# A decoder layer on eight cores: split sums over tokens, one ring of six cache pages, keys multiplied by GpSimd

## The chip, the cores and the metric

The kernel runs on all eight cores of one Trainium2 chip. Every core reads the whole set of weights and does its own share of the work; the cores exchange nothing. The metric is the device time of one execution, in microseconds (us), of the slowest core. Three runs of the kernel before gave 839.67, 860.76 and 851.78 us, with a median of 851.78 us.

## The reference

One layer of a hybrid decoder, in 32-bit floats, for a prompt of 512 tokens and for 8 sample sequences with one new token each and 4096 cached positions in pages of 128.

```python
z = rmsnorm(h, g_mix) @ w_in                      # D_MODEL 2048 -> q | k | v | u | v_g, 1024 each
# prompt and sample: differential attention, 8 heads of 2 x 64, ALiBi
s1 = q[..., :64] @ k[..., :64] + bias; s2 = q[..., 64:] @ k[..., 64:] + bias
w = softmax(s1) - lam * softmax(s2)
o = rmsnorm(w @ v, g_sub) * (1 - lam_init)
# sample only: k_all, v_all = past pages of the cache (k_pool[page_table]) and the new row
u = gelu(z_u); gv = rmsnorm(gelu(z_g), g_v)
sg = u * (tril(W_s) @ gv + b)                     # within chunks of 128 positions, 8 groups
h = h + concat(o, sg) @ w_out
h = h + square(relu(rmsnorm(h, g_ffn) @ w_up)) @ w_down     # 2048 -> 8192 -> 2048
h = h + (p @ w_proj) * sigmoid(rmsnorm(h, g_ple) @ w_ple_gate)
y = rmsnorm(h, g_final)
```

The outputs are y for prompt and samples, the new rows of k and v, and the new rows of the gate's input.

## The kernel before, in words

A core owns 64 prompt tokens and one sample sequence with its 32 pages of keys and 32 pages of values. A weight matrix comes in slabs of 128 partitions x 2048 floats (1 MB each), which SyncE's queue loads into twelve places (slots); a load waits until the slab that held the place is used up, and the queue is worked in order. The stages on TensorE are, in order:

- **Queries and u**, 16 units: `unit` multiplies one slab with the chunk's 129 columns, in 16 steps.
- **Keys**, 8 heads: `keys` on TensorE multiplies all 514 columns. Weights and inputs are split: ScalarE copies them to the reduced format fp32r (`split_key_hi`, L1138), VectorE subtracts this from the original (`split_key_lo`, L1506), and TensorE adds three products (L813). After each head TensorE does `scores` (L841) of the head before and `turn_weights` (L852) of the one before that. The latter waits for `join` on VectorE (L1558, L1562).
- **Gates**, 8 units of 129 columns (`E_GV`), with the scores of the last head and the last two `turn_weights` between them.
- **Sums over tokens**, 16 groups (`sum_inputs`, L872): the attention weights of the own tokens, `wt` (512 columns), times the inputs of all tokens, x_keys, in four slabs. Each group is four products of 128 x 512 in plain 32-bit floats. VectorE takes each result out (`sums_out`, L1668).
- **Values**, 8 units of 130 columns on these sums (L795 with `xv`).
- **Wide products** (L1069): 160 slabs for output projection, MLP up and down, and gate. Each slab is split in two pieces (ScalarE L1266, VectorE L1747), and TensorE adds three products.

**The past of the sample** runs beside this. GpSimd issues the loads of the pages, 512 KB each, by an indirect DMA (`fetch`, L706), in the order of the list `FETCHES`: 32 of keys, then 32 of values. The first six wait for all of GpSimd's own sums and for the last but one unit of u. A key page is worked by VectorE alone: `score` multiplies it with the query in place (L1578) and reduces it (L1580). In heads 0 to 7 of the keys VectorE works 1, 3, 4, 3, 4, 3, 4 and 3 pages, and the last seven in the gates. A place is loaded again once its page is used (`k_used`, `v_used`). There are six places for keys, and for values six more, in the space that the splits of the wide products take later. The loads of these six wait for the end of the keys stage. After the last page VectorE scales and adds the bias (L1585, L1591), TensorE turns and spreads the maximum (L777, L864), VectorE subtracts it (L1607) and ScalarE takes the exponential. `weigh` (L895) then multiplies a pair of value pages with the probabilities: four products on quarters of the array. The 16 pairs stand behind the groups of the sums, from the fifth group on, four pairs for each three groups.

**Order of the weight loads** around the change, on SyncE's queue: the slabs of the keys, of the gates, four of x_keys (X0 to X3), then those of the values (V0 to V7) with the first six wide ones (OUT0 to OUT5) between them. X0 to X3 take the places that the third, fifth, sixth and seventh gate unit leave. V1 takes X0's, V2 X1's, V3 X2's, V4 X3's. OUT0 takes space that the last scores and the sample's scores leave, OUT1 to OUT3 the places of the pages, OUT4 that of `wt`.

## Time and profile before

| what | value |
|---|---|
| median of 3 runs (lowest, highest) | 851.78 us (839.67, 860.76) |
| the profiled execution: time | 829.48 us |
| its span on the slowest core, core 0 | 827.7 us |
| spans of the eight cores | 815.5 to 827.7 us |
| busy: TensorE / VectorE / ScalarE / GpSimd | 783.0 / 595.9 / 425.7 / 124.4 us |
| moved by DMA in all, mean rate | 257.68 MB, 311 GB/s |
| granted TensorE clock, mean of core 0 | 0.993 |

The span runs from the first to the last instruction of a core. A matmul's record overlaps the next, so that TensorE shows as busy where it is at a fraction of its pace; the starts of its instructions tell more than its busy share. The stages of core 0 end at about 79 us (queries and u), 183 us (keys), 215 us (gates), 294 us (sums over tokens) and 325 us (values). The wide products fill the rest.

### The profile page before, as it was taken

The page shows a single profiled execution, that of the slowest core. Times are in us where ns is not written, and L with a number is a line of the kernel's source. Part 1 is how long each engine was busy: PE and PEld are TensorE (multiplying, and loading weights), DVE is VectorE, ACT ScalarE, POOL GpSimd, SP SyncE. Part 2 cuts the span into 40 slices and gives each one's busy share as a digit, 9 for nine tenths or more (in the row PEclk, how much of TensorE's full clock was granted, in tenths as well). Part 3 has the DMA queues.
Part 4 walks back from the last instruction along what each step waited for, and adds up shares of the span by engine and source line. Part 5 has one row for each costly group of instructions (what it writes and reads, how often), then busy time and mean ns, then how long its engine had stood idle before and what let it go on. Part 6 is the DMA issues. An engine that isn't in the chain of part 4 may idle for free.

```text
span 827.7 us, 10721 instructions; the slowest of 8 cores (815.5 to 827.7 us)
## 1 busy us (share of the span) xinstructions
PE 783.0 (95%) x4269; PEld 522.8 (63%) x4269; DVE 595.9 (72%) x687; ACT 425.7 (51%) x520; POOL 124.4 (15%) x114
## 2 busy tenths in 40 slices
PE   6999999999999999999998999999999998999985
PEld 6989999999633488565554555555545554554543
DVE  3457789899412135999886888888778777787796
ACT  2333121202201022788885676777666666666775
POOL 2155332243334000000110111101000000000000
PEclk9999999999999999999999999999999999999998
DMA  8999976669999989999999999999999999999981
GB/s 237 344 310 342 315 257 203 204 212 323 336 314 323 335 257 341 319 340 340 346 345 322 344 340 341 336 344 338 340 342 341 334 342 345 340 337 339 344 307 33
DMA packets 41398, 257.68 MB, mean 311 GB/s; under 512 B 5006, under 2 KB 5134, under 8 KB 15106
## 3 DMA queue, kind: packets, MB, share of 16 engines
q1 hardware_dynamic: 31716, 222.47, 79.5%
q0 software_dynamic: 9632, 34.52, 13.5%
q8 instruction: 34, 0.56, 0.3%
q14 instruction: 16, 0.13, 0.1%
HBM read 255.90 MB, written 1.07 MB: 310 GB/s over the span
## 4 chain that ended last, share of the span: by engine, by line
DMA 40%; PE 36%; DVE 15%; ACT 4%; issue 4%; SPq 1%; POOL 0%; ACTq 0%; DVEq 0%
DMA weight_slot<-wide 18%; DMA weight_slot_sums<-wide 16%; PE acc L1069 15%; PE acc L795 10%; PE acc L872 5%; DVE w_lo L1747 4%; PE acc L813 4%; DMA weight_slot<-w_in 3%; DVE page L1578 3%; DMA page<-cache_v,rows 3%; DVE s_raw L1580 2%; ACT w_hi L1266 2%; DVE w_lo_more L1747 2%; PE ps_n L895 1%; ACT w_hi_more L1266 1%
## 5 line engine op out<-in xcount | busy, mean ns | idle before, releaser
L1747 DVE TENSOR_TENSOR w_lo<-weight_slot,w_hi 128x1024 fp32r<-128x1024 f32 x94 | 112.7, 1221 | 34.6 <-ACT w_hi L1266 33.8
L1266 ACT ACTIVATE w_hi<-weight_slot 128x1024 fp32r<-128x1024 f32 x94 | 97.1, 1055 | 55.8 <-DMA weight_slot<-wide 51.8
L1069 PE MATMUL acc<-w_hi,in_hi 128*65 128x512 f32 x288 | 115.3, 400 | 8.9 <-DVE w_lo L1747 7.7
L1069 PE MATMUL acc<-w_hi,in_lo 128*65 128x512 f32 x288 | 113.6, 395 | 0.0
L1069 PE MATMUL acc<-w_lo,in_hi 128*65 128x512 f32 x288 | 113.3, 393 | 0.0
L1069 PE MATMUL acc<-w_hi,hid_hi 128*65 128x512 f32 x192 | 78.5, 409 | 9.5 <-DVE w_lo L1747 9.2
L1069 PE MATMUL acc<-w_hi,hid_lo 128*65 128x512 f32 x192 | 75.6, 394 | 0.0
L1069 PE MATMUL acc<-w_lo,hid_hi 128*65 128x512 f32 x192 | 75.6, 394 | 0.0
L795 PE MATMUL acc<-x_chunk,weight_slot 128*128 128x129 f32 x544 | 64.7, 279 | 8.9 <-DVE x_chunk L1423 5.2
L795 PEld LDWEIGHTS acc<-x_chunk,weight_slot 128*128 128x128 f32 x544 | 63.3, 195 | 10.3 <-DVE x_chunk L1423 5.4
L1069 PEld LDWEIGHTS acc<-w_hi,in_hi 128*65 128x65 f32 x288 | 39.1, 136 | 43.8 <-DVE w_lo L1747 16.7
L758 POOL TENSOR_TENSOR relu_sq<-relu 65x512 f32<-65x512 f32 x16 | 22.2, 1388 | 278.8 <-ACT relu L1353 278.8
L1747 DVE TENSOR_TENSOR w_lo<-weight_slot_pages,w_hi 128x1024 fp32r<-128x1024 f32 x45 | 54.1, 1221 | 9.7 <-ACT w_hi L1266 9.3
L1069 PEld LDWEIGHTS acc<-w_hi,in_lo 128*65 128x65 f32 x288 | 39.0, 135 | 27.6 <-issue 0.2
L1266 ACT ACTIVATE w_hi<-weight_slot_pages 128x1024 fp32r<-128x1024 f32 x45 | 46.8, 1055 | 17.9 <-DMA weight_slot_pages<-wide 14.1
L1069 PEld LDWEIGHTS acc<-w_lo,in_hi 128*65 128x65 f32 x288 | 39.1, 136 | 22.4
L1668 DVE TENSOR_SCALAR xv<-acc,gains 128x512 f32<-128x512 f32 x16 | 12.0, 752 | 57.1 <-PE acc L872 54.4
L813 PE MATMUL acc<-x_hi,w_hi 128*128 128x258 f32 (+1 forms) x256 | 52.4, 286 | 0.0
L813 PE MATMUL acc<-x_lo,w_hi 128*128 128x258 f32 (+1 forms) x256 | 51.6, 283 | 0.0
L813 PE MATMUL acc<-x_hi,w_lo 128*128 128x258 f32 (+1 forms) x256 | 51.5, 282 | 0.0
L706 POOL DMA_INDIRECT page<-cache_k,rows x32 | 40.0, 1251 | 74.4 <-DVE s_raw L1580 72.0
L1069 PEld LDWEIGHTS acc<-w_hi,hid_hi 128*65 128x65 f32 x192 | 26.0, 135 | 38.7 <-DVE w_lo L1747 18.8
(295 smaller groups left out, 1533.7 us busy)
## 6 DMA issues: line engine op xcount, KB each, us to landing
weight_slot<-wide SPq DMA_DIRECT2D x63, 1024.0 KB, 18.0
weight_slot_pages<-wide SPq DMA_DIRECT2D x30, 1024.0 KB, 17.1
weight_slot<-w_in SPq DMA_DIRECT2D x27, 1024.0 KB, 11.4
weight_slot_dead<-wide SPq DMA_DIRECT2D x22, 1024.0 KB
weight_slot_sums<-wide SPq DMA_DIRECT2D x22, 1024.0 KB
weight_slot_keys<-wide SPq DMA_DIRECT2D x21, 1024.0 KB
weight_slot_mix<-w_in SPq DMA_DIRECT2D x7, 1024.0 KB
x_rest<-x_rest SPq DMA_DIRECT2D x4, 770.0 KB, 12.7
```

What stands on the lines that cost most here:

```text
L706: pool.indirect_dma_start(out=page_at(kind, g), out_offset=None, in_=t_in["cache_k" if kind == PAGE_K else "cache_v"], in_offset=bass.Indi ...
L758: pool.tensor_tensor(relu_sq[:, j % 2, :], relu[:, j % 2, :], relu[:, j % 2, :], ALU.mult).then_inc(relu_squared, 1)
L795: ins = pe.matmul(acc[:, bank, 0:cols], w[:, k, :], moving(k), start=(k == 0), stop=(k == KT - 1))
L813: ins = pe.matmul(acc[:, bank, 0:b - a], w[:, m % W_RING, at], x[:, k, a:b], start=(k == 0 and w is w_hi and x is x_hi), stop=(k == KT - 1 ...
L872: ins = pe.matmul(acc[:, bank, :], x[:, c, ft % SLAB_K * P:(ft % SLAB_K + 1) * P], wt[:, c, :, :].rearrange("p h n -> p (h n)"), start=(c ...
L895: ins = pe.matmul(ps_n[TILE * j:TILE * (j + 1), :], probs[:, g:g + 2, :].rearrange("p g c -> p (g c)"), page_at(PAGE_V, page_j)[:, i * BAN ...
L1069: ins = pe.matmul(acc[0:TO, bank, :], x[:, t, :], w[:, k * BANK:(k + 1) * BANK], start=(m == FIRST_PIECE[e] and k == 0 and ins is None), s ...
L1266: act.activation(wide_hi(m), slot[slot_of(s)][:, at:at + PIECE], ACT.Copy).then_inc(whi_done, 1)
L1578: dve.tensor_tensor(keys_in, keys_in, q_all[:, :], ALU.mult).then_inc(k_times_q, 1)
L1580: dve.tensor_reduce(s_raw[:, g, :], keys_in.rearrange("p (c d) -> p c d", d=HD), AX.X, ALU.add).then_inc(k_used, 1)
L1668: dve.tensor_scalar(xv[:, ft * XV + TO:ft * XV + TO + SEQ], bank, gains[:, G_MIX + ft:G_MIX + ft + 1], None, ALU.mult).then_inc(acc_left, 1)
L1747: dve.tensor_tensor(wide_lo(m), slot[slot_of(s)][:, at:at + PIECE], wide_hi(m).bitcast(F32), ALU.subtract).then_inc(wlo_done, 1)
```

## The change

Four things are changed at once.

1. **Sums over tokens** take split operands. ScalarE copies `wt` and, in eight pieces of 128 x 1024, x_keys to fp32r (`weights_hi`, `input_hi`); VectorE subtracts (`weights_lo`, `input_lo`); TensorE adds three products in place of one in plain floats. The pieces have a ring of two. A slab of x_keys is free for the next load once its second piece is split, not once its groups are multiplied.
2. **One ring of six pages** serves keys and values; the six more places are gone, and their space holds the split pieces.
3. **GpSimd multiplies every second page of keys** from the fourth page on, 15 of 32 (`times_query`), behind the fetch of the page three later in the list. VectorE only reduces them. In heads 0 to 7 VectorE now works 2, 4, 4, 4, 4, 4, 4 and 6 pages, and none in the gates.
4. **The softmax of the past** is moved into the first three gates, and the weighing of the value pages begins behind the fifth gate: two pairs, then one behind each of the next three, then one behind each of the first eleven groups of the sums.

The loads of OUT0 and OUT3 stand earlier in SyncE's order, and the first wide pieces wait for the end of the sums, no longer for the last value page.

```diff
-RING, MORE = 6, 6
+RING = 6
...
+    return [(kind, g, n % RING) for n, (kind, g) in enumerate(order)]
...
+GATES_BEFORE = 10
+POOLED = tuple(range(3, NPG, 2))
+TIMES_BEHIND = {FETCHES[g + 3][:2]: g for g in POOLED}
...
+X_PIECES, X_RING = KT // PIECE_K, 2
...
+PAGES_IN_HEAD = (2, 4, 4, 4, 4, 4, 4, 6)
+PAIRS_IN_GATES = (0, 0, 0, 0, 2, 1, 1, 1)
+PAIRS_IN_SUMS = (1, 1, 1, 1, 1, 1, 1, 1, 1, 1, 1, 0, 0, 0, 0, 0)
...
+                elif X0 <= held < V0:
+                    sp.wait_ge(xk_lo_done, 2 * (held - X0 + 1))
...
-            for s in range(K0, V0 + 3):
+            for s in range(K0, V0 + 2):
                 slab(s)
             slab(OUT0)
+            slab(V0 + 2)
             slab(V0 + 3)
             slab(OUT0 + 1)
             slab(OUT0 + 2)
+            slab(OUT0 + 3)
             slab(V0 + 4)
-            slab(OUT0 + 3)
...
+            def times_query(g):
+                pool.wait_ge(page_in[page_place(PAGE_K, g)], page_landed(PAGE_K, g))
+                pool.wait_ge(q_all_ready, 2)
+                keys_in = page_at(PAGE_K, g)
+                pool.tensor_tensor(keys_in, keys_in, q_all[:, :], ALU.mult).then_inc(k_times_pool, 1)
...
                 fetch(kind, g)
+                if (kind, g) in TIMES_BEHIND:
+                    times_query(TIMES_BEHIND[kind, g])
...
             def sum_inputs(ft):
                 bank = take_banks(E_X + ft)[0]
-                x = take_slab(X0 + ft // SLAB_K)
+                n, at = ft // PIECE_K, ft % PIECE_K * P
+                pe.wait_ge(xk_lo_done, n + 1)
                 for c in range(SEQ // P):
-                    ins = pe.matmul(acc[:, bank, :], x[:, c, ft % SLAB_K * P:(ft % SLAB_K + 1) * P],
-                                    wt[:, c, :, :].rearrange("p h n -> p (h n)"),
-                                    start=(c == 0), stop=(c == SEQ // P - 1))
+                    for x, w in ((xk_hi, wt_hi), (xk_hi, wt_lo), (xk_lo, wt_hi)):
+                        ins = pe.matmul(acc[:, bank, :], x[:, n % X_RING, c, at:at + P], w[:, c, :],
+                                        start=(c == 0 and x is xk_hi and w is wt_hi),
+                                        stop=(c == SEQ // P - 1 and x is xk_lo))
...
+                if g == 1:
+                    turn_max()
+                if g == 2:
+                    spread_max()
+                weigh_pairs(PAIRS_IN_GATES[g])
+
+            pe.wait_ge(wt_lo_done, 1)
             for ft in range(KT):
                 sum_inputs(ft)
...
+                weigh_pairs(PAIRS_IN_SUMS[ft])
...
+            def weights_hi():
+                act.wait_ge(wt_ready, H)
+                act.wait_ge(group_done, E_GV)
+                act.activation(wt_hi[:, :, :], wt[:, :, :, :].rearrange("p c h n -> p c (h n)"), ACT.Copy
+                               ).then_inc(wt_hi_done, 1)
+            def input_hi(n):
+                act.wait_ge(slab_in[slot_of(X0 + n // 2)], landed(X0 + n // 2))
+                if n >= X_RING:
+                    act.wait_ge(group_done, E_X + PIECE_K * (n - X_RING + 1))
+                act.activation(xk_hi[:, n % X_RING, :, :], x_piece(n), ACT.Copy).then_inc(xk_hi_done, 1)
...
+            def weights_lo():
+                dve.wait_ge(wt_hi_done, 1)
+                dve.tensor_tensor(wt_lo[:, :, :], wt[:, :, :, :].rearrange("p c h n -> p c (h n)"),
+                                  wt_hi[:, :, :].bitcast(F32), ALU.subtract).then_inc(wt_lo_done, 1)
+            def input_lo(n):
+                dve.wait_ge(xk_hi_done, n + 1)
+                dve.tensor_tensor(xk_lo[:, n % X_RING, :, :], x_piece(n), xk_hi[:, n % X_RING, :, :].bitcast(F32),
+                                  ALU.subtract).then_inc(xk_lo_done, 1)
...
                 keys_in = page_at(PAGE_K, g)
+                if g in POOLED:
+                    dve.wait_ge(k_times_pool, POOLED.index(g) + 1)
+                else:
+                    dve.wait_ge(page_in[page_place(PAGE_K, g)], page_landed(PAGE_K, g))
...
-                score_pages((3 if h % 2 == 0 else 2) if h >= 1 else 1)
+                score_pages(PAGES_IN_HEAD[h] - PAGES_IN_HEAD[h] // 2)
                 keys(h)
```

## Rows read from the trace of the kernel before

**Rows 1.** The page: rate of the DMA in 40 slices of 20.7 us

```profile
GB/s 237 344 310 342 315 257 203 204 212 323 336 314 323 335 257 341 319 340 340 346 345 322 344 340 341 336 344 338 340 342 341 334 342 345 340 337 339 344 307 33
```

**Rows 2.** Stages of core 0: stretch, length, busy times, clock, DMA share, GB/s

```profile
79.00:200.00 121.00, 120.31 (x972) 115.98 (x971) 107.03 (x149) 26.94 (x49) 45.90 (x41) 1.00 0.78 253
200.00:215.00 15.00, 15.00 (x136) 14.98 (x135) 9.47 (x14) 1.98 (x9) 4.04 (x5) 1.00 0.99 317
215.00:294.00 79.00, 76.92 (x293) 29.93 (x291) 20.32 (x44) 8.97 (x14) 23.38 (x25) 1.00 0.98 323
600.00:800.00 200.00, 188.08 (x791) 103.18 (x790) 157.44 (x146) 134.91 (x145) 0.00 (x0) 1.00 1.00 340
```

**Rows 3.** Chain that ended last, in order of time: start, length, what

```profile
78.79 23.17 PE acc L813 x192
101.97 0.86 PE ps_s L841 x2
...
119.44 1.05 ACT w_hi L1138
...
132.48 1.05 ACT w_hi L1138
...
147.92 1.06 ACT w_hi L1138
...
160.97 1.06 ACT w_hi L1138
...
200.64 14.29 PE acc L795 x128
...
234.16 3.63 PE acc L872 x8
237.79 1.00 PE ps_n L895 x8
...
270.65 22.36 DMA page<-cache_v,rows
...
337.67 21.05 PE acc L1069 x90
...
473.73 17.14 DMA weight_slot<-wide
```

**Rows 4.** Timeline of VectorE in one head of the keys stage

```profile
149.00 1.23 DVE L1506 TENSOR_TENSOR w_lo<-weight_slot,w_hi 128x1024 fp32r<-128x1024 f32 x1 [1.28 <-ACT w_hi L1138]
...
150.94 1.22 DVE L1578 TENSOR_TENSOR page<-page,q_all 128x1024 f32<-128x1024 f32 x1
152.19 1.22 DVE L1580 TENSOR_REDUCE s_raw<-page 128x16 f32<-128x1024 f32 x1
153.32 0.41 DVE L1568 TENSOR_TENSOR wt<-ps_t,rstd_key 128x256 f32<-128x256 f32 x1
```

**Rows 5.** Timeline of TensorE, between heads 2 and 3

```profile
115.07 0.61 PE L852 MATMUL ps_t<-mix_w,pr 128*128 128x128 f32 x4
```

**Rows 6.** Timeline of VectorE: its `join` in head 2, then two splits

```profile
111.13 0.29 DVE L1562 TENSOR_SCALAR mix_w<-lam_sel,row_r 128x128 f32<-128x128 f32 x1
...
37.55 0.70 DVE L1417 TENSOR_TENSOR x_lo<-x_chunk,x_hi 128x516 fp32r<-128x516 f32 x1
...
45.83 2.32 DVE L1478 TENSOR_TENSOR diag<-ident,q_t 128x1024 f32<-128x1024 f32 x1
50.52 1.38 DVE L1417 TENSOR_TENSOR x_lo<-x_chunk,x_hi 128x516 fp32r<-128x516 f32 x1
```

**Rows 7.** Timeline of GpSimd: one addition three times, a squaring, two fetches

```profile
35.04 0.86 POOL L719 TENSOR_TENSOR x_sq<-x_sq 128x385 f32<-128x385 f32 x1
...
47.14 1.73 POOL L719 TENSOR_TENSOR x_sq<-x_sq 128x385 f32<-128x385 f32 x1
...
48.95 2.40 POOL L719 TENSOR_TENSOR x_sq<-x_sq 128x385 f32<-128x385 f32 x1
...
385.36 1.12 POOL L758 TENSOR_TENSOR relu_sq<-relu 65x512 f32<-65x512 f32 x1 [113.78 <-ACT relu L1353]
...
101.28 1.67 POOL L706 DMA_INDIRECT page<-cache_k,rows  x1 [3.92 <-DVE s_raw L1580]
118.85 0.93 POOL L706 DMA_INDIRECT page<-cache_k,rows  x1 [0.71 <-DVE s_raw L1580]
```

**Rows 8.** Waits of SyncE's queue: total us, times, longest us

```profile
SPq L611 <- PE acc L872: 65.9, 4, 19.1
```

More of the change, by code:

```diff
@@ L142, in page_fetches @@
     order += [(PAGE_V, g) for g in range(NPG)]
-    fetches, turn_of_six = [], 0
-    for kind, g in order:
-        if kind == PAGE_V and g % (RING + MORE) < MORE:
-            place = RING + g % (RING + MORE)
-        else:
-            place = turn_of_six % RING
-            turn_of_six += 1
-        fetches.append((kind, g, place))
-    return fetches
+    return [(kind, g, n % RING) for n, (kind, g) in enumerate(order)]
 FETCHES = page_fetches()
@@ L265, in wide_bank @@
     return e if e < OUTS else e % 2 * 2
-WEIGH_FROM = 4
-def weighed(ft):
-    return 2 * (4 * (ft - WEIGH_FROM + 1) // 3) if ft >= WEIGH_FROM else 0
-assert weighed(KT - 1) == NPG
+PAGES_IN_HEAD = (2, 4, 4, 4, 4, 4, 4, 6)
+PAIRS_IN_GATES = (0, 0, 0, 0, 2, 1, 1, 1)
+PAIRS_IN_SUMS = (1, 1, 1, 1, 1, 1, 1, 1, 1, 1, 1, 0, 0, 0, 0, 0)
+assert 2 * (sum(PAIRS_IN_GATES) + sum(PAIRS_IN_SUMS)) == NPG
 MIX_PARTS = ((H, H + G // 2), (H + G // 2, KT), (0, H))
@@ L365, in build_layer @@
         page = r_pages.tensor("page", [P, RING, H * QK])
+        wt_lo = r_pages.again().tensor("wt_lo", [P, SEQ // P, H * OWN], F32R)
         wt = r_pages.tensor("wt", [P, SEQ // P, H, OWN])
@@ L381, in build_layer @@
         q_all = h_early.tensor("q_all", [P, H * QK])
-        mx_map = h_early.again()
         sc = h_early.tensor("sc", [P, SEQ])
@@ L562, in page_at, with x_piece @@
         def page_at(kind, g):
-            place = page_place(kind, g)
-            return page[:, place, :] if place < RING else page_more[:, place - RING, :]
+            return page[:, page_place(kind, g), :]
         def half(i):
             return slice(i * HALF_K, (i + 1) * HALF_K)
+        def x_piece(n):
+            columns = slot[slot_of(X0 + n // 2)][:, :].rearrange("p (c n) -> p c n", n=BANK)
+            return columns[:, :, n % 2 * PIECE_K * P:(n % 2 + 1) * PIECE_K * P]
         PART_K = KT // X_PARTS
@@ L899, in weigh, with weigh_pairs @@
                 ins.then_inc(v_used, 2)
+            weighed = 0
+            def weigh_pairs(n):
+                nonlocal weighed
+                for _ in range(n):
+                    weigh(weighed)
+                    weighed += 2
             pe.wait_ge(ones_set, 1)
@@ L945, in _ @@
                     turn_weights(H - 1)
-            turn_max()
-            pe.wait_ge(wt_ready, H)
+                if g == 1:
[4 more added lines that the diff above has]
+            pe.wait_ge(wt_lo_done, 1)
             for ft in range(KT):
                 sum_inputs(ft)
-                if ft == 0:
-                    spread_max()
-                for g in range(weighed(ft - 1), weighed(ft), 2):
-                    weigh(g)
+                weigh_pairs(PAIRS_IN_SUMS[ft])
                 i, f = ft // SLAB_K, ft % SLAB_K
@@ L1656, in _ @@
                     weights_out(H - 1)
-                score_pages(2 if g < 2 else 1)
-                if g == G - 2:
+                if g < 0:
+                    score_pages(2)
+                if g == 0:
                     score_pages(NPG)
                     softmax_max()
-            softmax_max_all()
+                if g == 1:
+                    softmax_max_all()
+                if g == 2:
+                    softmax_shift()
+                if g == 5:
+                    weights_lo()
+                if g == 6:
+                    input_lo(0)
+                if g == 7:
+                    input_lo(1)
             dve.wait_ge(own_kept, H)
@@ L1692, in _ @@
                 sums_out(ft)
+                if ft % 2 == 1 and ft // 2 + X_RING < X_PIECES:
+                    input_lo(ft // 2 + X_RING)
                 if ft == 4:
```

77 lines of the change are left out of this document (39 added, 38 removed).

## The prediction

> **What bounds the kernel now.** I read the DMA rate over the whole span first. From about 310 us on it lies near 340 GB/s, and in the chain of waits the wide stage is a row of slab loads: it ends when the bytes are in [rows 1, 3]. Whatever is won or lost before 325 us (the end of the values) counts only as far as it moves that stream. So the second view is the table of stages. In the keys stage the DMA carries 253 GB/s, at a share of 0.78: there is room. In the sums over tokens it carries 323 GB/s at 0.98, though TensorE is the engine that works without pause: there is almost none [rows 2]. Third, the paces inside the stages. A head of the keys costs TensorE 23.17 / 2 = 11.6 us of products, 0.86 of scores and 0.8 for turning the weights, 13.3 us. VectorE's heads follow each other at 13.0 and 15.4 us in turn (119.44, 132.48, 147.92, 160.97), 14.2 on average [rows 3]. It falls behind TensorE by 0.9 us a head, but has a slack: its join of head 2 was at 111.1 and TensorE's turn of that head began at 115.07, 3.6 us after the join's end [rows 5, 6]. So the keys stage goes at TensorE's pace, just so.
>
> **The change part by part.** Times are of the profiled execution: span 827.7, time 829.5.
>
> *Keys: VectorE's work.* A page costs VectorE 1.25 us for the multiplication and 1.13 for the reduction, from start to start [rows 4]. The head of 13.0 us had three pages, 7.1 us. Now every head from 2 to 6 has four, of which two are only reduced: 4 x 1.13 + 2 x 1.25 = 7.0 us. Taken alone, this gives 13.0 us in every head, below TensorE's 13.3, with the seven pages of the gates done as well.
>
> *Keys: GpSimd's price.* No row shows GpSimd multiplying a page. The addition of 385 columns took 0.86 us, the squaring of 512 took 1.12: about 2.2 us for 1024. But the same addition of 385 took 1.73 and 2.40 us where VectorE ran a two-operand instruction on SBUF beside it, and VectorE's subtraction of 516 took 1.38 us in place of 0.70, its 1024 columns 2.32 in place of 1.23 [rows 4, 6, 7]. The loss is each time about what the other one had left: they take turns. The Trainium skill, "SBUF — State Buffer", section "Who interferes with whom", says so: a VectorE instruction with two SBUF inputs and a GpSimd one that reads SBUF exclude each other, and the second waits for the whole of the first. The trace agrees (0.86 against 1.73 and 2.40 us), and by that rule the change gets back little of what it moves to GpSimd.
>
> In each head VectorE has four such instructions, two splits and two multiplications, 4.8 us, and GpSimd now has two, 4.4 us. Where do they fall? GpSimd starts a fetch when VectorE has reduced the even page, needs 0.93 to 1.67 us for it [rows 7], and then multiplies. After the first half of a head this is just when VectorE comes to its second split (reduction 1.13, taking out the weights 0.34): one waits for the other, and if the split goes first, the multiplication behind it waits. I take 1.9 us. After the second half VectorE reads PSUM and then idles 1.3 us for ScalarE [rows 4], which covers all but about 0.5. Sum 2.4 us a head. The bounds are nothing (all behind reductions) and 4.4. VectorE's head becomes 15.4 us, 2.1 more than TensorE's. Over heads 2 to 7 that is 12.6 us, less the slack of 3.6: **the keys stage ends 9 us later**, at 192. What is late then is `join`, for which TensorE waits before each turn. Queued behind GpSimd's multiplications are the fetches, 1 us each; four fetches and two multiplications make 9 us of a head's 15.4, so GpSimd keeps up.
>
> *Gates.* The last head has six pages, so the scores of head 7, behind gate 0, wait for VectorE about 2.5 us. Five pairs are weighed here at 1.00 us [rows 3], +5; the turn and spread of the maximum, +0.4. Before, the gates ended at 215; now at 183 + 9 + 32 + 8 = 232. The 2 us splitting of the weights (twice 1.05 on ScalarE, twice 1.2 on VectorE [rows 3, 4]) and the pieces of X0 lie beside gates 5 to 7, where VectorE has nothing else: nothing. If X0 were late they would come onto the path.
>
> *Sums over tokens.* A group takes 3.63 us now [rows 3]. A product of 512 columns in the reduced format took 21.05 / 90 = 0.234 us, so twelve take 2.8 us. That row has 65 columns of weights; in the keys, with 128, 192 products of 258 columns took 0.121 us each [rows 3], so twelve of 512 lie between 2.8 and 2.9. **Saved: 16 x 0.83 = 13.3 us.** The pieces cost ScalarE 8 x 1.05 and VectorE 8 x 1.2 us, beside TensorE's 5.6 us for two groups: nothing. Five pairs fewer stand here: -5.
>
> *The ring of six.* This is where the gain meets its floor. Now the values' third load of places begins only when the first two pairs are weighed, behind gate 4. Gate 4 starts at 192 + 4 x 3.6 [rows 3] + 2.5 + 2.7 for scores, turns and maximum = 212, and two pairs are done at 217.5. From there 26 pages (0.524 MB each, 13.6 MB) and with them eight slabs (X1 to X3, V0 to V3, OUT0; 8.4 MB) have to come: 22.0 MB at 323 to 335 GB/s [rows 1, 2] are 66 to 68 us. The fetches have no precedence: a page issued at 270.65 among slabs took 22.36 us [rows 3], and only three pairs are in flight. So the last pages land at about 284. Then come one pair, five groups (14 us) and the small products (2.5): **the values start at 302 to 304, before at 294.** TensorE alone would have been there at 232 + 79 - 13.3 - 5 = 293. So of the 18 us taken out, pages give back some 10 as waits behind the first groups. If fewer of the eight slabs get ahead (V2 and V3 are asked for late), it is 2 x 3.1 us less: 296.
>
> *SyncE's order.* A slab of x_keys is free about four groups earlier; the queue waited 65.9 us there [rows 8]. This keeps the DMA busy, but the rate of 323 GB/s says that there were only some 4 us to win. OUT4 still waits for the end of the sums, V5 for V0: a few us of pause remain at that end.
>
> *What reaches the end.* The values and the start of the wide stage are as before, so all is 9 us later on TensorE. Counted in bytes: eight pages more are in by the end of the keys (4.2 MB, 12 us of DMA), but that stage is 9 us longer at 253 GB/s, of which a quarter is idle, and in the first four gates nothing but slabs can be loaded, one for each gate, with some 6 us idle. That comes to +5 to +10. Sum: 829.5 + 9 = 838.5, **1.011 of before, 861 us on the median of 851.8.** I put 860.
>
> **The rivals.**
>
> *No turns taken (gain of nothing to 1.5%).* GpSimd's multiplications fall behind reductions. Then the keys end at 182 or 183, the gates at 223, the floor of the pages gives 207 + 67 + 17.5 = 291.5: -2.5 us, 849. If pages also come ahead of the slabs, the 12 us of DMA from the keys stage count in full: 839. For it: VectorE's reductions are 4.5 us of each head. Against it: the order of fetch and multiplication is tied to VectorE's own, and the rows show long losses wherever both had two operands.
>
> *The other side, slower by more than 2%.* VectorE's head decides. If each fetch takes 1.67 us rather than 0.93, the multiplication comes later in both halves, meets the first split of the next head after the idle time, and the cost is 3.4 to 3.9 us a head: 16.7 us a head, 6 x 3.4 - 3.6 = 17 us at the end of the keys, 870 us with the rest as above. It decides from a loss of 3.4 us a head on.
>
> *The three products are not faster with 128 columns of weights.* Then a group would stay at 3.6 us, and of the 13 us that stand in the sums again some 10 fill the waits for pages: 3 us more than forecast, 863. The keys, with such weights, leave at most 0.1 us a group for it; I give it no chance of its own.
>
> **How the numbers follow.** Turns as worked out, 852 to 867 us: 0.50. None taken, 845 to 852: 0.22. None, and pages ahead of the slabs, 833 to 845: 0.10. Loss over 3.4 us a head, 867 to 880: 0.18. This kernel's measurement tells about 2% from no change (its own three runs lie 2.5% apart), so 834.7 and 868.8 us are the bounds. Above them: the last case and the upper edge of the first, 0.26. Below: most of a half of the third with the scatter of the median, 0.08. Within: 0.66. Range 838 to 880: it leaves out the lower half of the third case and the scatter above the last.
>
> **What would show it.** The split of TensorE's heads: 15.4 us apart where I am right, 13.3 for the first rival, over 16.5 for the second. GpSimd's multiplication in rows of 2.2 us where alone and up to 3.4 where it waits; VectorE's splits of 1.23 us at up to 3.4. A group of the sums at 2.8 us. TensorE's waits for value pages of some 10 us in all behind gate 4 and the first groups. The start of the values near 303. I am wrong if the keys end before 185, if `weigh` waits less than 4 us, or if the wide stage does not run at DMA pace and gives TensorE's earlier or later start back.

## The result: 3.4% slower

The changed kernel took 872.67 us (median of four runs, 866.27 to 877.19), the kernel before 845.72 us beside it (837.8 to 860.76). The ratio is **1.034, 95% interval 1.027 to 1.042**. Comparisons leave out executions in which one half of the chip was disturbed; where too few are left, no interval is given. The profiled execution took 866.27 us, with a span of 864.5 us on core 5; that is 36.8 us over the span before. Some 8 of these 36.8 us are not the change's: the trace of the kernel before comes from another session, in which it took 829.48 us, and the ratio compares 866.27 and 868.59 us with 839.67 and 837.8 us, 28.7 us apart.

The page of the changed kernel: busy time, the clock and the DMA rate in 40 slices of 21.6 us, and the chain of waits.

```profile
PE 788.2 (91%) x4333; PEld 541.2 (63%) x4333; DVE 610.4 (71%) x681; ACT 433.3 (50%) x528; POOL 169.6 (20%) x129
...
PEclk9999989999978989999999999999999999999998
...
GB/s 236 339 314 336 289 238 195 217 200 320 219 333 263 305 188 164 325 315 337 342 333 324 329 342 336 339 338 338 341 339 331 343 341 333 340 344 332 334 341 52
...
DMA 35%; PE 30%; DVE 16%; ACT 5%; issue 4%; POOL 1%; ACTq 0%; DVEq 0%
```

The digits of the clock now fall to 7 and 8 in the keys stage and the sums, and the rate shows holes between 216 and 346 us that [rows 1] don't have. From 346 us on it is as before. The stages tell the same (first instruction of each on TensorE; core 5 after, core 0 before, and the mean of the eight cores of each):

| | before, core 0 | after, core 5 | before, mean | after, mean |
|---|---|---|---|---|
| gates start | 183.0 | 199.0 | 182.9 | 200.0 |
| sums start | 214.9 | 241.5 | 214.9 | 244.5 |
| values start | 294.1 | 329.2 | 292.2 | 326.7 |
| wide products start | 325.9 | 360.9 | 323.9 | 358.3 |
| wide products, start to end | 501.8 | 503.6 | 498.9 | 502.3 |

On the two slowest cores, then, the keys lose 16.0 us, the gates 10.7, the sums 8.4 and the wide products 1.8, and the values win 0.1: 36.8 in all. The wide products give nothing of the delay back. In the twelve profiles of the experiments they took 494 to 504 us from their start (mean of the cores), whether that was early or late. They took 494 to 498 us in e1 to e4, 498 to 499 in e5 to e8 and 502 to 504 in e9 to e12: their length goes with the session and not with their start (e6 and e7, in one session, start them at 356.6 and 339.7 and need 498.1 and 498.6). So the start of the values is what to look at in every experiment.

**The keys: turns.** The timeline of VectorE in the changed kernel (start, duration, engine, line, operation):

```profile
124.64 0.42 DVE L1575 TENSOR_TENSOR k_t<-acc,rstd 128x258 f32<-128x258 f32 x1
124.97 0.42 DVE L1576 TENSOR_TENSOR k_t<-acc,rstd 128x256 f32<-128x256 f32 x1
126.66 1.65 DVE L1545 TENSOR_TENSOR w_lo<-weight_slot,w_hi 128x1024 fp32r<-128x1024 f32 x1 [1.27 <-ACT w_hi L1162]
...
130.28 2.34 DVE L1622 TENSOR_REDUCE s_raw<-page 128x16 f32<-128x1024 f32 x2
132.54 0.41 DVE L1607 TENSOR_TENSOR wt<-ps_t,rstd_key 128x256 f32<-128x256 f32 x1
132.87 3.35 DVE L1545 TENSOR_TENSOR w_lo<-weight_slot,w_hi 128x1024 fp32r<-128x1024 f32 x1
...
136.33 0.29 DVE L1601 TENSOR_SCALAR mix_w<-lam_sel,row_r 128x128 f32<-128x128 f32 x1
```

The same stretch on GpSimd:

```profile
124.83 2.39 POOL L723 TENSOR_TENSOR page<-page,q_all 128x1024 f32<-128x1024 f32 x1
127.38 1.78 POOL L712 DMA_INDIRECT page<-cache_k,rows  x1 [0.16 <-issue]
131.77 0.94 POOL L712 DMA_INDIRECT page<-cache_k,rows  x1 [2.61 <-DVE s_raw L1622]
132.73 2.40 POOL L723 TENSOR_TENSOR page<-page,q_all 128x1024 f32<-128x1024 f32 x1
135.29 1.78 POOL L712 DMA_INDIRECT page<-cache_k,rows  x1 [0.16 <-issue]
```

GpSimd's multiplications end at 127.22 and 135.13. VectorE's splits, 1.23 us in [rows 4], end at 128.31 and 136.22: each time 1.09 us after the multiplication, wherever they had started. The loss is 0.42 + 2.12 = 2.5 us a head. The join (L1601) stands right behind the long split, and joins follow each other at exactly the forecast's 15.4 us (120.92, 136.33, 151.74, 167.12, 182.53).

**The sums: pages.** The waits of the changed kernel (who waited for whom: us in all, times, longest), of those that TensorE has for value pages:

```profile
PEld ps_n L911 <- issue: 24.1, 14, 10.8
PE ps_n L911 <- DMA page<-cache_v,rows: 19.1, 5, 10.4
```

The chain of waits between 240 and 315 us (start, duration, what):

```profile
239.20 24.38 DMA page<-cache_v,rows
...
263.71 1.76 PE ps_n L911 x8
265.47 3.87 PE acc L888 x12
...
274.62 1.92 POOL page L712
...
276.82 10.06 DMA page<-cache_v,rows
...
294.58 14.12 DMA page<-cache_v,rows
...
308.84 1.93 PE ps_n L911 x8
```

48.6 us of this stretch are loads of value pages, and for the last part of each TensorE has nothing else to do. The last pair is weighed at 308.8; in the forecast it was 284.

### The profile page after: what moved, and what is told of

It is laid out like the page before. It is cut to its first block, busy times and chain, and to the rows that moved or that the text cites. A ratio compares the mean times of both kernels' runs of the same rounds, so it can differ in the third digit from the quotient of the medians.

```text
span 864.5 us, 10885 instructions; the slowest of 8 cores (851.0 to 864.5 us)
## 1 busy us (share of the span) xinstructions
PE 788.2 (91%) x4333; PEld 541.2 (63%) x4333; DVE 610.4 (71%) x681; ACT 433.3 (50%) x528; POOL 169.6 (20%) x129
## 4 chain that ended last, share of the span: by engine, by line
DMA 35%; PE 30%; DVE 16%; ACT 5%; issue 4%; POOL 1%; ACTq 0%; DVEq 0%
DMA weight_slot_sums<-wide 21%; PE acc L1093 18%; DMA page<-cache_v,rows 6%; PE acc L810 6%; DMA weight_slot_keys<-wide 4%; DVE w_lo L1810 3%; DVE s_raw L1622 3%; PE acc L888 3%; DVE page L1620 3%; DVE w_lo L1545 3%; DMA weight_slot<-wide 2%; DVE w_lo_more L1810 2%; ACT w_hi L1305 2%; DMA page<-cache_k,rows 1%; POOL page L712 1%
## 5 line engine op out<-in xcount | busy, mean ns | idle before, releaser
L1093 PE MATMUL acc<-w_hi,in_hi 128*65 128x512 f32 x288 | 115.7, 402 | 10.4 <-DVE w_lo L1810 9.1
L1305 ACT ACTIVATE w_hi<-weight_slot_pages 128x1024 fp32r<-128x1024 f32 x45 | 46.8, 1055 | 17.4 <-DMA weight_slot_pages<-wide 13.5
L712 POOL DMA_INDIRECT page<-cache_v,rows x32 | 37.7, 1178 | 61.1 <-PE ps_n L911 54.4
```

What stands on the lines that cost most here:

```text
L712: pool.indirect_dma_start(out=page_at(kind, g), out_offset=None, in_=t_in["cache_k" if kind == PAGE_K else "cache_v"], in_offset=bass.Indi ...
L1093: ins = pe.matmul(acc[0:TO, bank, :], x[:, t, :], w[:, k * BANK:(k + 1) * BANK], start=(m == FIRST_PIECE[e] and k == 0 and ins is None), s ...
L1305: act.activation(wide_hi(m), slot[slot_of(s)][:, at:at + PIECE], ACT.Copy).then_inc(whi_done, 1)
```

## The experiments

"Starts" below are the means over eight cores for the start of the gates / the sums / the values, in us, as in the table: 182.9 / 214.9 / 292.2 before, 200.0 / 244.5 / 326.7 after. Each ratio is against the kernel before in the same session. There were three such sessions, e1 to e4, e5 to e8 and e9 to e12, and ratios are best compared inside one: e8, the changed kernel with unused work, has 1.042 where the changed kernel itself has 1.034 in a fourth. A letter in an expectation names the theory that is stated beside it; A in e1, e2 and e4 is that GpSimd and VectorE take turns and that this makes the keys late.

### Who makes the keys late

**e1_vector_multiplies.** The changed kernel, but VectorE multiplies all pages:

```diff
-POOLED = tuple(range(3, NPG, 2))
+POOLED = ()
```

> The kernel after, with one part undone: VectorE multiplies all 32 pages of keys, GpSimd none; pages per head, ring of six and the rest stay. Theory A (VectorE and GpSimd take turns on SBUF, so GpSimd gives back 2.5 us a head of the 2.5 us it takes off): a head of VectorE costs 13.0 + 2 x 1.25 = 15.5 us, as after (15.4); the keys end at 197 to 201 us (after: 199), the total is within 0.6% of after. Rival B (GpSimd does relieve VectorE, and the longer keys stage is the seven pages that were moved from the gates into the heads): heads of 17 to 18 us, keys end at 206 or later, total 1% above after.

Measured: 858.52 us (857.58 to 862.25), ratio 1.0357 [1.0327, 1.0387]; starts 196.2 / 242.1 / 323.5. VectorE in this kernel:

```profile
147.39 1.28 DVE L1545 TENSOR_TENSOR w_lo<-weight_slot,w_hi 128x1024 fp32r<-128x1024 f32 x1
...
148.78 0.28 DVE L1601 TENSOR_SCALAR mix_w<-lam_sel,row_r 128x128 f32<-128x128 f32 x1
148.98 1.22 DVE L1620 TENSOR_TENSOR page<-page,q_all 128x1024 f32<-128x1024 f32 x1
```

The split is short again, but the joins are still 15.4 us apart (117.91, 133.35, 148.78). Two multiplications more, 2.5 us, and two turns less, 2.5 us: what GpSimd takes off VectorE it takes away again by standing in its way. Moving fifteen multiplications was worth nothing. The first join is at 117.91, though, against 120.92 with GpSimd: a second cost of turns, before the stretch that the forecast counted. So the keys end at 196.2, a little before the expected 197 to 201 and 3.8 us before those of the changed kernel.

**e2_gpsimd_alone.** The kernel before, with GpSimd's multiplication of every second page and nothing else of the change:

```diff
+POOLED = tuple(range(3, NPG, 2))
+TIMES_BEHIND = {FETCHES[g + 3][:2]: g for g in POOLED}
...
+                if (kind, g) in TIMES_BEHIND:
+                    times_query(TIMES_BEHIND[kind, g])
```

> The kernel before, with one part of the change: GpSimd multiplies every second page of keys from the fourth on; pages per head, rings, sums and softmax as before. Theory A: VectorE is relieved of 1.25 us for each of 1.7 pages a head and loses 2.5 us to turns, so its heads become 14.6 us on average in place of 14.2; the joins of heads 2 to 7 come later and TensorE waits 2 to 6 us in all; keys end at 185 to 189 us (before: 183), total 0 to 0.8% above before. Rival B: VectorE's heads shrink to 12.5 us, keys end at 182, total the same as before or up to 0.3% below.

Measured: 845.12 us (833.15 to 856.79), no interval; two of the four runs took 836.24 and 833.15 us beside 829.01, about 0.5 to 0.9% more. Starts 188.8 / 220.2 / 297.5; splits of up to 2.79 us. Taking work off VectorE alone makes the kernel a little slower, as A says. With the old distribution of pages over the heads the keys lose 5.9 us; the new distribution without GpSimd lost 13.3 (e1), and both together lose 17.1.

**e4_in_step.** The changed kernel, with GpSimd's multiplication placed where VectorE reduces: it waits for VectorE's own multiplication of an earlier page, two reductions of which are then ahead.

```diff
-TIMES_BEHIND = {FETCHES[g + 3][:2]: g for g in POOLED}
+TIMES_BEHIND = {FETCHES[g + 2][:2]: g for g in POOLED[1:]}
...
+                pool.wait_ge(k_times_q, sum(n not in POOLED for n in range(g - 2)))
...
+            times_query(POOLED[0])
```

> The kernel after, with the start of GpSimd's multiplications moved alone: each waits until VectorE has multiplied the even page of a half head and then runs beside VectorE's two reductions, which have one operand each; the fetch behind it waits instead. Theory A: VectorE's heads are 13.0 us, TensorE's 13.3, its splits take 1.23 us throughout; keys end at 184 to 187 us (after: 199), and all that follows is 12 to 15 us earlier; total 1.2 to 1.8% below after, still above before by 1.5 to 2%. Rival B (GpSimd's and VectorE's instructions do not exclude each other, the delay is in the hand-over or the page loads): heads stay at 15.4 us, keys end at 197 or later, total as after.

Measured: 844.36 us (836.62 to 875.62), ratio **1.0186 [1.0112, 1.0260]**; starts 187.0 / 226.6 / 304.9. The ratio rests on two runs, 839.38 and 849.34 us; the two shortest, 836.62 and 839.38 us, are 0.9 and 1.3% over 829.01. VectorE, and below it GpSimd:

```profile
143.56 2.35 DVE L1624 TENSOR_REDUCE s_raw<-page 128x16 f32<-128x1024 f32 x2
145.83 0.41 DVE L1609 TENSOR_TENSOR wt<-ps_t,rstd_key 128x256 f32<-128x256 f32 x1
146.16 1.21 DVE L1547 TENSOR_TENSOR w_lo<-weight_slot,w_hi 128x1024 fp32r<-128x1024 f32 x1
```

```profile
143.70 2.42 POOL L724 TENSOR_TENSOR page<-page,q_all 128x1024 f32<-128x1024 f32 x1 [1.29 <-DVE page L1622]
```

The multiplication now runs from 143.70 to 146.12, wholly beside two reductions and a read of PSUM, and neither engine pays: splits of 1.21 to 1.33 us (one of 3.35 in head 1), joins 12.8 us apart. This settles A: the new distribution needs GpSimd's help (13.3 us late without it, 4.1 with it), and the turns take that help away. The same work at another moment gives back 13 us at the end of the keys, 22 at the start of the values (12 to 15 were expected of all that follows), and 1.5 of the 3.4%; against e1, in its own session, it is 1.7 points.

### What the sums are worth, and what holds them

**e3_plain_sums.** The changed kernel with the sums in plain floats as before, the slab given free at its groups' end:

```diff
-                elif X0 <= held < V0:
-                    sp.wait_ge(xk_lo_done, 2 * (held - X0 + 1))
...
-                    for x, w in ((xk_hi, wt_hi), (xk_hi, wt_lo), (xk_lo, wt_hi)):
...
+                    ins = pe.matmul(acc[:, bank, :], x[:, c, ft % SLAB_K * P:(ft % SLAB_K + 1) * P],
...
```

> The kernel after, with one part undone: the sums over tokens as one product of plain floats, a slab of x_keys free when its groups are multiplied. Theory A (what the three products save is spent on waits for value pages and at a clock that falls in the waits): of the 13 us that come back on TensorE a good half fill waits, the values start 3 to 8 us later than after (329), total 0.4 to 1% above after. Rival C (the splits and the early release of the slabs of x_keys, which brings a burst of slabs ahead of the pages, are themselves what costs): the burst is gone, pages come earlier, the values start at or before 329, total at or below after.

Measured: 867.89 us (863.64 to 868.83), ratio 1.0478 [1.0450, 1.0505]; starts 198.5 / 246.1 / 331.0. The three products save TensorE 16 x 0.83 = 13.3 us, and in the changed kernel the values start only 4.3 us earlier than here. But this run undoes two things at once, the products and the early release of the slabs. The run that differs from it by the products alone is e5, below: values 10.8 us earlier there (320.2 against 331.0), ratio 1.0350 against 1.0478. So most of the 13.3 us reach the values, and in these profiles the early release takes more than half of them back.

**e7_in_step_plain.** e4 with these plain sums (both edits above).

> The kernel with GpSimd's multiplications in step with VectorE's reductions, and with the sums as one product of plain floats. Against the run in step with three products (1.019 of before, values start at 299 to 309 on the cores looked at) it prices the three products without the long keys stage. If the waits for pages take most of the 13 us here too: values start 3 to 8 us later, total 1.022 to 1.028 of before. If the saving is on the path in full: 12 to 14 us later, 1.034 of before.

Measured: 846.23 us in the profiled execution, no interval; starts 186.8 / 226.7 / 308.0. The last pair of pages is weighed at 287.8 (mean over cores), in e4 at 287.4. With groups 0.83 us longer, eleven of them ahead of that pair, it did not come later, so that only the last five groups, with no pair behind them, keep their gain: 3.1 us here, against 5 x 0.83 = 4.2. As in e3, though, the slabs are held here too. Against e9, which differs by the products alone, the last pair stands 61.1 us behind the start of the sums here and 57.2 there: of the 9.1 us that eleven groups save, 3.9 arrive and the waits for pages take the rest.

**e6_three_pairs.** The changed kernel with one pair more in the gates:

```diff
-PAIRS_IN_GATES = (0, 0, 0, 0, 2, 1, 1, 1)
-PAIRS_IN_SUMS = (1, 1, 1, 1, 1, 1, 1, 1, 1, 1, 1, 0, 0, 0, 0, 0)
+PAIRS_IN_GATES = (0, 0, 0, 0, 3, 1, 1, 1)
+PAIRS_IN_SUMS = (0, 1, 1, 1, 1, 1, 1, 1, 1, 1, 1, 0, 0, 0, 0, 0)
```

> The kernel after, with three pairs weighed behind gate 4 in place of two, and none behind group 0; the other pairs stay. All six places are then asked for again some 4 us earlier, before the slabs X2 and X3. Theory F (the ring of six starts its second round too late and its pages land behind a burst of slabs): the long wait behind group 0 is shorter by 4 to 6 us, values start 4 to 6 us earlier than after, total 0.4 to 0.8% below. Rival E (bytes): the same pages are waited for behind group 1 for as long, no change over 2 us.

Measured: 864.03 us (860.11 to 866.35), ratio 1.0390 [1.0336, 1.0444]; starts 199.1 / 254.0 / 324.9. The wait moved from the sums (70.9 us in place of 82.2) into the gates (55.0 in place of 44.4). Giving the places free sooner gains little, since TensorE mostly stands in front of the same loads, only earlier: the values start 1.8 us before those of the changed kernel, where theory F wanted 4 to 6. All eight cores of this profile had a lowered clock (see below); against the cores of the changed kernel and of e8 that had it too it is 3.7 and 4.5 us, so F is not ruled out.

### The slabs among the pages

The ring's second round of value pages (V6 to V9) is asked for at 226.3 us on core 5. SyncE's queue, whose issues follow, lets five slabs of 1 MB go in the ten microseconds from 232:

```profile
232.17 0.33 SPq L619 DMA_DIRECT2D weight_slot_sums<-x_keys  x1
235.44 0.33 SPq L619 DMA_DIRECT2D weight_slot<-x_keys  x1
240.20 1.79 SPq L619 DMA_DIRECT2D weight_slot<-w_in  x2
242.12 0.50 SPq L619 DMA_DIRECT2D weight_slot_dead<-wide  x1
275.76 0.33 SPq L619 DMA_DIRECT2D weight_slot_keys<-w_in  x1
```

Then the queue asks for nothing for 34 us. Pages V10 to V15 are issued from 232.5 to 243.1; V13, issued at 239.20, is the load of 24.38 us in the chain above. Core 3 shows the landings of all of them. Its pages V10 to V15, then V16 to V21, which come behind the burst (count, median us from issue to landing):

```profile
page<-cache_v,rows POOLq DMA_INDIRECT x6, 21.8
...
page<-cache_v,rows POOLq DMA_INDIRECT x6, 5.9
```

The kernel before had loads as long: on its cores 4 to 7 the first ten value pages took 15 to 30 us. But it had twelve places, and TensorE on its core 0 waited 2.0 us for pages in all.

**e5_slabs_held.** The changed kernel, a slab of x_keys released when its groups are done, as before:

```diff
-                elif X0 <= held < V0:
-                    sp.wait_ge(xk_lo_done, 2 * (held - X0 + 1))
```

> The kernel after, with a slab of x_keys released when its groups are multiplied, as before, and not when its second piece is split. In the trace after, five slab loads are asked for between 232 and 242 us, and the value pages asked for in that time take 15 to 22 us; TensorE then waits 10.6 us behind group 0. Theory D (the early release puts slabs in front of the pages): V1, OUT0 and V2 are asked for later, the pages of the sixth to eighth pair land some 5 us earlier, the wait behind group 0 falls to 3 to 7 us, the values start 2 to 5 us earlier than after (329), total 0.2 to 0.6% below. Rival E (what lacks is bytes, not order): the wait moves to later pairs and values start within 2 us of 329 or later, since V2 to V4 then come late; total the same or up to 0.5% above.

Measured: 860.09 us (858.72 to 861.27), ratio 1.0350 [1.0310, 1.0391]; starts 199.0 / 244.6 / 320.2. V10 to V15 on its core 6:

```profile
page<-cache_v,rows POOLq DMA_INDIRECT x6, 17.7
```

On four cores of each kernel that show all landings these six pages took 17.8 to 26.8 us in the changed kernel and 12.5 to 20.1 here. The sums take 75.7 us in place of 82.2, and the values start 6.5 us earlier, as theory D says and rather more. The ratio equals that of the whole change (1.034), but that one is of another session. Beside it in its own session stands e8, 1.0424 [1.0372, 1.0476], whose values start 5.4 us later: its shortest, 865.12 us, lies above all four here. The early release costs about 0.7% by this comparison; the intervals still touch, and e8 also has its unused work, so the size is not settled.

**e9_in_step_held.** e4 and e5 together.

> GpSimd in step, and the slabs of x_keys released when their groups are multiplied. With the release alone undone the values started 6.5 us earlier on the mean of the cores (320.2 against 326.7). Theory D (slabs ahead of pages): it adds to the run in step, whose values start at 304.9 on the mean: 299 to 301, total 1.010 to 1.014 of before. Rival E (bytes): in step the DMA is nearly full from 190 us on, so the order gives under 2 us: 303 to 305, 1.017 to 1.021.

Measured: 848.75 us (845.4 to 872.33), before there 851.63 (836.02 to 863.54), ratio **1.0100 [1.0061, 1.0140]**; starts 188.5 / 230.3 / 304.5. It is the fastest of the versions together with e11. Its sums take 74.2 us where those of e4 take 78.3, again for the held slabs; but its keys end 1.5 us later and its gates take 2.2 more, so that the values start no earlier. Its interval overlaps that of e4. In this run some key pages came late: GpSimd's multiplication waited 3.23 us for one, met a split after all, and the split took 2.98 us. The order of e4 is fragile in that way.

### The clock behind a wait

The changed kernel in windows of core 5 (window; its length, then busy us and instructions of TensorE, its weight loads, VectorE, ScalarE, GpSimd; granted clock, DMA share, GB/s):

```profile
123.00:136.50 13.50, 13.50 (x98) 13.50 (x98) 12.12 (x15) 3.08 (x5) 9.66 (x6) 0.84 0.66 220
199.00:241.50 42.50, 39.36 (x320) 33.64 (x318) 18.81 (x35) 11.45 (x27) 17.12 (x14) 0.96 0.87 274
238.00:260.00 22.00, 11.31 (x56) 7.13 (x55) 4.06 (x5) 1.38 (x2) 5.61 (x6) 0.70 0.99 333
260.00:282.00 22.00, 19.84 (x94) 11.53 (x96) 7.29 (x10) 3.89 (x5) 8.47 (x8) 0.91 0.86 262
244.00:256.00 12.00, 1.63 (x11) 0.36 (x9) 2.55 (x2) 0.00 (x0) 0.00 (x1) 0.62 1.00 337
256.00:261.00 5.00, 5.00 (x17) 3.38 (x12) 0.00 (x0) 0.00 (x0) 1.87 (x2) 0.55 0.96 321
304.00:347.00 43.00, 38.16 (x250) 33.36 (x251) 14.48 (x39) 8.72 (x15) 0.00 (x0) 0.92 0.58 176
```

TensorE around its longest wait:

```profile
243.93 0.39 PE L888 MATMUL acc<-wt_lo,xk_hi 128*128 128x512 f32 x1
244.16 0.40 PE L888 MATMUL acc<-wt_hi,xk_lo 128*128 128x512 f32 x1
254.93 1.94 PE L911 MATMUL ps_n<-page,probs 128*32 128x512 f32 x8 [10.37 <-DMA page<-cache_v,rows]
256.79 0.80 PE L888 MATMUL acc<-wt_hi,xk_hi 128*128 128x512 f32 x1
257.38 0.63 PE L888 MATMUL acc<-wt_lo,xk_hi 128*128 128x512 f32 x1
257.81 0.63 PE L888 MATMUL acc<-wt_hi,xk_lo 128*128 128x512 f32 x1
```

Ahead of the wait a product follows the last after 0.23 us, behind it after 0.43, and the pair takes 1.94 us in place of 1.06. The engine works at the lower of its two levels, 1.2 GHz, until 260.4: some 2.7 us lost after 10.4 us of waiting.

**e8_filler.** The changed kernel, with work for TensorE in the place of that wait; its result is used by nothing:

```diff
+                if ft == 0:
+                    for _ in range(40):
+                        pe.matmul(ps_o[:, 0:P], ones[:, :], ones[:, :], start=True, stop=True)
```

> The kernel after, with 40 products of 128 x 128 in plain floats (some 9 us) put behind group 0, where TensorE waited 10.6 us for value pages; their result is not used. Theory G (the wait itself costs more than its length, since the granted clock of the stretch behind it was 0.55): group 1 runs at full clock, 2.8 us in place of 4.4, values start 1 to 2 us earlier than after, total 0 to 0.2% below. Rival: the clock is low there for another reason (power of all eight cores): group 1 still takes over 4 us.

Measured: 866.32 us (865.12 to 884.7), ratio 1.0424 [1.0372, 1.0476]; starts 198.9 / 244.9 / 325.6. The same two windows on its core 4, where group 0 starts at 240.3 and the unused products run from 243.2 to 252.3:

```profile
244.00:256.00 12.00, 11.65 (x93) 10.26 (x92) 2.07 (x2) 0.00 (x0) 1.69 (x2) 1.00 0.98 339
256.00:261.00 5.00, 2.86 (x16) 1.40 (x16) 2.94 (x4) 2.03 (x2) 1.01 (x2) 1.00 1.00 354
```

The clock holds at 1.00 in place of 0.62 and 0.55; the pair behind takes 1.06 us and the products of group 1 follow each other after 0.23 us. So it is the wait that brings the clock down (theory G). But the values start only 1.1 us earlier and the time does not fall: pages are still what TensorE waits for next.

**A lowered clock that stays.** The slowest core of this run, core 1, shows something else. Its granted clock is 0.81 from about 120 to 290 us, ahead of the filler as well as behind it, and the products of all these groups follow each other after 0.26 us. Cores 6 and 7 of the changed kernel have the same from about 160 us. The gates there, and group 0 on core 1 of e8:

```profile
200.00:240.00 40.00, 38.08 (x272) 33.87 (x270) 15.94 (x31) 9.11 (x22) 13.56 (x12) 0.81 0.88 266
246.00:250.00 4.00, 4.00 (x21) 2.80 (x14) 1.09 (x2) 1.29 (x2) 1.88 (x2) 0.81 1.00 288
```

In the profiles of the versions with late keys two cores have it in the changed kernel, four in e1 and e8, six in e5 and all eight in e3 and e6; none in the kernel before, e4, e7 and e9. It always falls on both cores of a pair (0 and 1, 2 and 3, and so on). What it costs is seen inside one profile: the gates take 46.8 us on cores 6 and 7 of the changed kernel and 43.6 on the other six, and in e8 the values start at 329.4 on the four slowed cores and at 321.9 on the others. It begins within some 50 us behind the first long wait of TensorE in the keys. In the sessions of e1 to e8 each of the 20 runs of such versions has at least two cores with a mean clock under 0.96, and 13 of the 14 runs of the kernel before have none. In the third session 9 of 16 runs of the kernel before have some too, so late keys are not its only cause, and what holds it is not shown. The means of e1, e3, e5, e6 and e8 mix both kinds of cores. Like with like, e5 still starts its values 6.8 us before the changed kernel on slowed cores and 10.5 on the others, and e3, all slowed, starts them 9.2 us after the slowed cores of e5 and 2.4 after those of the changed kernel.

### Versions put together

**e10_in_step_wide_early.** e4, and the load of OUT0 moved ahead of X1:

```diff
-            for s in range(K0, V0 + 2):
+            for s in range(K0, X0 + 1):
                 slab(s)
             slab(OUT0)
+            for s in range(X0 + 1, V0 + 2):
+                slab(s)
```

> GpSimd in step, early release kept, and the load of OUT0 moved in SyncE's order from behind V1 to behind X0. Its place is free once the sample's scores are done, at gate 0 or 1, and in the gates the DMA had 274 GB/s. Theory H (the gates leave the DMA idle and the burst behind them is what the pages wait for): one slab less ahead of the pages of pair 5, values start 2 to 4 us earlier than in step alone (304.9 on the mean), total 1.012 to 1.017 of before. Rival: OUT0 only takes the place of X1 in time, X1 comes later and its split delays group 2; values start at 304 or later, total the same.

Measured: 858.78 us (852.5 to 864.46), ratio 1.0229 [0.9912, 1.0546], inconclusive; starts 197.1 / 239.9 / 317.8. In its profile six cores had the granted clock of 0.81 from 80 to 200 us, so these starts say nothing of the load's new place, and the question of theory H stays open.

**e11_in_step_held_wide_early.** e4, e5 and e10 together.

> All three: GpSimd in step, slabs of x_keys released when multiplied, OUT0 behind X0. If theories D and H both hold: values start at 297 to 300 us on the mean, total 1.005 to 1.011 of before; if bytes alone decide, 303 to 305 and 1.017 to 1.021.

Measured: 852.24 us (840.74 to 883.79), ratio 1.0077 [1.0009, 1.0144]; starts 191.2 / 234.9 / 304.5. Not to be told from e9. Cores 0 and 1 of its profile had the lowered clock.

**e12_in_step_three_pairs.** These three and e6's third pair behind the fifth gate.

> As the kernel with all three, and three pairs weighed behind gate 4, none behind group 0. In the kernel after this gave 1.8 us on the mean start of the values, within what two runs differ by. Theory F (ring's second round starts too late): 2 to 4 us earlier than with all three. Rival (order of bytes is settled by then): within 1.5 us. If anything here beats the kernel before it is this one; I expect 1.003 to 1.010.

Measured: 849.71 us (844.5 to 852.18), ratio 1.0119 [0.9994, 1.0243]; starts 188.7 / 239.2 / 302.4. As in e6, what the sums win the gates lose.

None of them beats the kernel before. Without the turns, 12.7 us are left at the start of the values in e4 (304.9 against 292.2): 4.1 of them from the keys, 7.6 from the gates and 1.0 from the sums, where the products' 13 us and the five pairs fewer have gone into waits for pages (4.1 of it, by e9, because slabs were ahead of them).

## Why the forecast missed

Forecast 860 us, measured 872.67; 1.011 against 1.034. The direction and the mechanism in the keys held; of the size the forecast had a third (9 us of the 28.7 between runs of one session). Two steps failed, the start of the turns in the keys and the pages as a stream of bytes, and two things had no term: what slabs released early do to the pages, and the clock.

- **VectorE's head of 15.4 us: held.** 15.4, with a loss of 2.5 us against 2.4. GpSimd's multiplication took 2.40 us, not 2.2. The Trainium skill, "SBUF — State Buffer", section "Who interferes with whom", has the second instruction wait for the whole of the first; the trace agrees, as both splits ended 1.09 us behind the multiplication. By the same section of the Trainium skill an instruction of VectorE with one SBUF input does not contend; e4 agrees: beside its reductions 2.42 us of GpSimd cost VectorE nothing.
- **"12.6 us, less the slack of 3.6": the step that failed in the keys.** I let the first join come one head's loss later. But in the new distribution VectorE works 2 + 4 + 2 = 8 pages ahead of it, before 1 + 3 + 1 = 5, and turns begin in head 1 already (splits of 1.86 and 3.67 us there, 1.67 and 3.62 in head 2 ahead of the join: 5.9 us over 4 x 1.23). The join came at 120.92, 9.8 us later than in [rows 6], and TensorE's turn at 121.36, 6.3 later than in [rows 5]. e1 splits the 9.8: 6.8 come with the new distribution when VectorE multiplies every page, 3.0 more when GpSimd does its share. With that the stage ends 6.3 + 5 x 2.1 = 16.8 us later, measured 16.0; forecast 9.
- **Gates: +8, measured +10.7.** The five pairs cost their 5 us and the scores of head 7 waited 2.8 us (forecast 2.5). The last pair met the first page wait (0.3 us), and the clock was at 0.96 over the stage. The mean of the cores is +12.5: +11.7 on the six without the clock of 0.81, +14.9 on the two with it. e4, where the keys end nearly in time, has +7.6.
- **A group at 2.8 us: held.** Twelve products 0.233 us apart where the clock is high; 0.26 on the cores at 0.81 and 0.43 behind a long wait.
- **"22.0 MB at 323 to 335 GB/s": the step that failed in the sums.** I took the pages as a stream that fills the DMA. They are a ring of six: each load waits for a pair, the pair for its pages, the pages for the slabs ahead of them. The round began at 226.3, not 217.5 (8.8 us, from the keys), and the same bytes took 82 us, not 66 to 68: 268 GB/s, with 333 between 238 and 260 us, in the slabs' burst, and 262 in the 22 us behind it. 8.8 + 15 make the 24 us by which the last page was late (308 against 284). Waits for pages: 19.1 us, forecast 10, and behind the two longest the half clock. That pages hold the sums was right. But the forecast counted the early release only as a gain ("keeps the DMA busy"): e5 and e9 take it back and win 6.5 and 4.1 us of sums. And the products are worth 3 us of 13, as the third rival had it, only together with it; with held slabs the values start 9 us earlier for them (e5 against e3). That the rest of the floor is the time of a load and its place in the ring of six, not bytes, is argued from the 268 GB/s and from the kernel before, whose loads took as long with twelve places: no run changed the size of the ring.
- **The wide products run at the DMA's pace from their start: held** (494 to 504 us, by session). The small credit of "+5 to +10" for bytes already in was none: DMA share between 304 and 347 us was 0.58.
- **The rival "loss over 3.4 us a head", 867 to 880 us, held the measured time by another way.** Its loss a head did not occur, and it had nothing of the late pages. The rival without turns fell with the first splits of 3.35 us. The chance of over 2% slower stood at 0.26.

**Settled** by experiments: the turns, and their 13 us at the keys and 22 at the values (e1, e4); that the early release of the slabs delays the pages and lengthens the sums (e5, e9); that the clock behind group 0 falls by the wait (e8). **Open**: what the early release costs in time; what the ring of six costs against the twelve places before; what holds the clock at 0.81 in the versions with late keys; how much of the remaining 1% is the weighing in the gates.

## What to carry to other kernels

Before work goes from VectorE to GpSimd, write down which of VectorE's instructions read two operands from SBUF, and put GpSimd's beside the others with an explicit wait; otherwise the move can give back all that it takes (2.5 of 2.5 us here). Where an engine runs ahead or behind by a slack, recount everything that stands in front of the first hand-over, not only the pace after it. Where a small ring of loads feeds an engine, time saved on that engine can turn into waits for the next load, so count the ring by how long a load takes under the traffic beside it (18 to 27 us here in the burst, 6 behind it) and not by bytes over bandwidth alone. Before a place is given free early, ask what the next load in it will stand in front of. And an experiment that undoes two parts of a change at once needs a partner that undoes one.

## Not expected of the hardware

- After waits of 10.4 and 5 us TensorE came back at 1.2 GHz (granted clock 0.55 from 256 to 261 us); products took 0.43 us instead of 0.23. In the keys, after the wait of 6 us, the clock was 0.84 over the next head. The means of the cores fell from between 0.988 and 0.995 to between 0.947 and 0.979. A clock of 0.81 over more than 100 us came on pairs of cores, in every version with late keys.
- The issue of a page's load takes turns with VectorE too. It took GpSimd 0.94 us and 1.78 us in turn through the keys. All 101 long ones between 90 and 185 us, on all eight cores, began while VectorE was in an instruction with two operands from SBUF, and ended 0.81 to 0.87 us behind it (129.16 behind the split that ends at 128.31, 137.07 behind that of 136.22 in the rows above); none of the 92 short ones did.
- A page of 0.5 MB, 5 to 8 us from issue to landing where little runs beside it, took 18 to 27 us with five slabs issued within some ten microseconds, at a rate of 333 to 337 GB/s.
